# Interleaving the last query products and the first gathered tile's routing with the making of the gate matrix

## What was changed

The last pass is cut into twice as many units of half the size (in layer 0 one chunk for two tiles, in layer 1 two chunks for one tile). None of them is ahead of G any more. One unit's queries stand behind every `EVERY` pieces of G (6 in layer 0, 8 in layer 1), its key products two pieces later; ScalarE moves them at the matching pieces, and the last key products stand behind the last piece. VectorE searches the first gathered tile behind pieces 7, 15, 23 and 31 and takes its 13 routing steps one at a time, every 4 pieces from piece 36 in layer 0, every 2 from piece 34 in layer 1. The query weights' loads are placed between the stores of G. The third dense tile's pick transposes, their move and a wait move by a few places.

```diff
@@ -1401,10 +1401,10 @@
         self.ng, self.nd = len(self.GT), len(self.DT)
         self.SEQ = self.DT + [self.GT[0]] + self.GT[:0:-1]
         self.passes = [[p] for p in range(self.nd + 1)] + [list(range(self.nd + 1, self.nt))]
-        self.units = [(p, m, 4 // len(self.passes[p])) for p in range(self.nd + 2)
-                      for m in range(0, 2 * PH, 4 // len(self.passes[p]))]
+        self.size = [4] * (self.nd + 1) + [2 // len(self.passes[-1])]
+        self.units = [(p, m, self.size[p]) for p in range(self.nd + 2) for m in range(0, 2 * PH, self.size[p])]
         self.first = [[u[0] for u in self.units].index(p) for p in range(self.nd + 2)] + [len(self.units)]
-        self.ahead = 2 if layer == 0 else 0
+        self.every = 32 * self.nd // (len(self.units) - self.first[self.nd + 1])
         self.homes = [t for t in self.DT + self.GT] + ([4, 5] if layer == 1 else [])
         self.total = self.ng * PICKS
         self.early = 0
@@ -1446,10 +1446,15 @@
     KIND1 = NTX
     REST = first[nd + 1]
     SEARCH2 = NU - REST
-    CAND2 = [0, 2 * SEARCH2, 44]
+    CAND2 = [0, SEARCH2, 44]
     EXP_BLOCK = [0, CAND2[1] + 7, CAND2[2] + 7]
     CHUNKS = 16 * (nd + 2)
-    CHUNKS_AHEAD = min(CHUNKS, plan.chunks_done(REST + plan.ahead - 1) + 3)
+    CHUNKS_AHEAD = 16 * (nd + 1) + 3
+    EVERY = plan.every
+    ROUTE_EVERY = 4 if layer == 0 else 2
+    ROUTE_FROM = 32 // ROUTE_EVERY + 1
+    EXP_GATHERED = ROUTE_EVERY * (ROUTE_FROM + 6)
+    PER_UNIT = plan.size[-1]
 
     upto = plan.upto
 
@@ -1463,7 +1468,7 @@
         gelus = core.ring[:, 14336:14336 + 4 * nd * P].rearrange("p (a n) -> p a n", a=4)
         skT = work[:, 0:2048].rearrange("p (m n) -> p m n", n=KEYS)
         qT = work[:, 2048:3072].rearrange("p (a n) -> p a n", a=2)
-        sc2 = work[:, 3072:7168].rearrange("p (n x) -> p n x", x=512)
+        sc2 = work[:, 3072:7168].rearrange("p (n x) -> p n x", x=256)
         rows = work[:, 7168:9216].rearrange("p (a d) -> p a d", a=2)
         hotA = work[:, 7168:8704].rearrange("p (a t n) -> p a t n", a=HOTS, t=4)
         hotB = work[:, 8704:10240].rearrange("p (a t n) -> p a t n", a=HOTS, t=4)
@@ -1596,10 +1601,14 @@
                 load_u(j)
             for j in range(4):
                 load_v(j)
+            sent = CHUNKS_AHEAD
             for e in range(NE):
                 sp.wait_ge(S["Ge"], 4 * (e + 1))
                 sp.dma_start(gd[e], pieces[:, e % 2].rearrange("p j t -> p (j t)")).then_inc(s_piece[e % 2], 16)
-            for x in range(CHUNKS_AHEAD, CHUNKS):
+                while sent < CHUNKS and (sent - CHUNKS_AHEAD) // PER_UNIT * EVERY + EVERY <= 4 * (e + 1):
+                    load_wq(sent)
+                    sent += 1
+            for x in range(sent, CHUNKS):
                 load_wq(x)
             for i in range(2):
                 sp.wait_ge(s_piece[i], 16 * (NE // 2))
@@ -1790,17 +1799,24 @@
             if nd == 3:
                 gate_exp(2, pk[:, 0, 2])
             move_picks(1)
-            move_units(REST, REST + plan.ahead)
             weighted_hot(0)
             for d in range(nd):
                 for q in range(32):
-                    if d == 1 and q == 31 and nd == 3:
+                    if d == 1 and q == 0 and nd == 3:
                         move_picks(2)
                     if 32 * d + q + 1 < 32 * nd:
                         weighted_hot(32 * d + q + 1)
                     move_G(d, q)
-            move_units(REST + plan.ahead, NU)
-            gate_exp(nd, gate[:, 0])
+                    n = 32 * d + q
+                    if n % EVERY == EVERY - 1:
+                        move_q(REST + n // EVERY)
+                    if n % EVERY == 2 and n > EVERY:
+                        move_s(REST + n // EVERY - 1)
+                    if n == EXP_GATHERED:
+                        gate_exp(nd, gate[:, 0])
+            move_s(NU - 1)
+            if EXP_GATHERED is None:
+                gate_exp(nd, gate[:, 0])
             for i in range(2):
                 act.wait_ge(s_piece[i], 16 * (NE // 2))
             act.wait_ge(S["hspill"], 16 * nt)
@@ -2072,12 +2088,16 @@
             for d in range(nd):
                 for q in range(32):
                     hot(d, q)
-            search_pass(nd)
-            for step in range(13):
-                route_gathered(0, 0, nd, step)
+                    n = 32 * d + q
+                    if n % 8 == 7 and n // 8 < 4:
+                        search(first[nd] + n // 8)
+                    if n % ROUTE_EVERY == 0 and 0 <= n // ROUTE_EVERY - ROUTE_FROM < 13:
+                        if n == ROUTE_EVERY * ROUTE_FROM:
+                            found_wait(first[nd + 1] - 1)
+                        route_gathered(0, 0, nd, n // ROUTE_EVERY - ROUTE_FROM)
             for j in range(NB):
-                if j % 2 == 0 and j // 2 < SEARCH2:
-                    search(REST + j // 2)
+                if j < SEARCH2:
+                    search(REST + j)
                 for g in range(1, ng):
                     if 0 <= j - CAND2[g] < 13:
                         if j == CAND2[g]:
@@ -2165,8 +2185,14 @@
                 for a in range(3):
                     last = nc.tensor.transpose(bank[:, 4 + d % 2, a * P:(a + 1) * P], pk[:, d % 2, a, :], core.ident[:])
                 last.then_inc(S["tpk"], 1)
-                if d < 2:
-                    pe.wait_ge(S["pT"], d + 1)
+                pe.wait_ge(S["pT"], d + 1)
+
+            def rest_of_scores(n):
+
+                if n % EVERY == EVERY - 1:
+                    queries(REST + n // EVERY)
+                if n % EVERY == 1 and n > EVERY:
+                    key_scores(REST + n // EVERY - 1)
 
             def build_G(d):
                 for q in range(32):
@@ -2179,6 +2205,7 @@
                         last = nc.tensor.matmul(bank[:, n % 4, :].rearrange("p (j t) -> p t j", t=4)[:, t, :],
                                                 hotA[:, n % HOTS, t, :], hotB[:, n % HOTS, t, :], start=True, stop=True)
                     last.then_inc(S["G"], 1)
+                    rest_of_scores(n)
 
             def score_block(j):
                 pe.wait_ge(s_u[j % 4], 16 * (j // 4 + 1))
@@ -2216,17 +2243,15 @@
             for p in range(2, nd + 1):
                 score_units(first[p], first[p + 1])
             turn_picks(1, first[nd + 1])
-            if plan.ahead:
-                score_units(REST, REST + plan.ahead)
             pe.wait_ge(S["fT"], nt)
             pe.wait_ge(S["gated"], nt)
             build_G(0)
             if nd == 3:
-                turn_picks(2, REST + plan.ahead)
+                turn_picks(2, REST + 32 // EVERY)
             for d in range(1, nd):
                 build_G(d)
             pe.wait_ge(S["pT"], nd)
-            score_units(REST + plan.ahead, NU)
+            key_scores(NU - 1)
             pe.wait_ge(S["sc"], NU)
             score_block(0)
             score_block(1)
```

## What the kernel has to compute

```python
def one(xb):
    qh = (xb @ w_q).reshape(PEER_TOKENS, PEER_HEADS, 2, PEER_HALF)
    s = jnp.einsum('thpd,hpnd->thpn', qh, sub_keys).astype(jnp.float32)
    s1, i1 = lax.top_k(s[:, :, 0], PEER_TOPK)
    s2, i2 = lax.top_k(s[:, :, 1], PEER_TOPK)
    cand = (s1[..., :, None] + s2[..., None, :]).reshape(PEER_TOKENS, PEER_HEADS, PEER_TOPK * PEER_TOPK)
    sc, ci = lax.top_k(cand, PEER_TOPK)
    e = jnp.take_along_axis(i1, ci // PEER_TOPK, axis=-1) * PEER_N_KEYS + \
        jnp.take_along_axis(i2, ci % PEER_TOPK, axis=-1)
    gate = jax.nn.softmax(sc, axis=-1)
    ue, ve = u[e], v[e]
    act = jax.nn.gelu(jnp.einsum('thkd,td->thk', ue, xb).astype(jnp.float32), approximate=False)
    return jnp.einsum('thk,thkd->td', (gate * act).astype(ve.dtype), ve)
```

## Baseline

| | |
|---|---|
| time, median of 3 runs | 4443.82 us (4442.41 to 4448.77) |
| the profiled execution's own time, its span | 4453.44 us, 4451.4 us |
| mean granted TensorE clock in it | 0.939 of full speed |
| busy: PE / DVE / ACT / POOL | 3835.7 / 3085.2 / 1123.1 / 1616.2 us |
| HBM traffic over the span | 272 GB/s |
| L2179, G's products (PE), 1280 instructions | busy 187.6 us, idle before 80.7 us (ACT L1745) |
| L1745, weighting of the one-hots (ACT), 640 instructions | busy 218.1 us, idle before 0.8 us |
| L2198, values of the blocks (PE), 2560 instructions | busy 1199.3 us |

### Profiler output for the unedited kernel

How to read it: one execution, slowest core, us unless ns; L and a number is a source line. 1 busy time by engine, 2 the same in 40 slices (tenths; PEclk the granted TensorE clock), 3 DMA queues, 4 the chain that set the end, 5 groups by cost and what they waited for, 6 DMA issues and landing times. The chain is left out here.

```text
span 4451.4 us, 46833 instructions
## 1 busy us (share of the span) xinstructions
PE 3835.7 (86%) x16385; PEld 2566.4 (58%) x16385; DVE 3085.2 (69%) x5492; ACT 1123.1 (25%) x3328; POOL 1616.2 (36%) x1125
## 2 busy tenths in 40 slices
PE   6985679888789989999999996889868889888987
PEld 4875657568564444454444443676756556555654
DVE  5868778468789997797777762153888966666663
ACT  2324323112941111111111112231191111111111
POOL 4225457100015555465555542200002444444431
PEclk7997889999999999999999997989999999999998
DMA  3110046547359999999999991203548999999995
GB/s 129 58 47 1 1 155 200 183 139 231 161 201 406 414 415 408 420 412 419 417 418 416 412 380 53 91 1 106 166 189 334 414 418 416 419 414 417 419 416 201
DMA packets 350600, 1214.99 MB, mean 273 GB/s; under 512 B 24928, under 2 KB 164384, under 8 KB 263328
## 3 DMA queue, kind: packets, MB, share of 16 engines
q0 software_dynamic: 92160, 671.13, 36.1%
q1 hardware_dynamic: 254464, 527.25, 32.6%
q10 hardware_dynamic: 3744, 13.63, 0.8%
HBM read 1160.43 MB, written 51.48 MB: 272 GB/s over the span
## 5 line engine op out<-in xcount | busy, mean ns | idle before, releaser
L2198 PE MATMUL peer_bank<-h,peer_work 128*128 128x512 f32 x2560 | 1199.3, 617 | 183.4 <-POOL peer_work L1660 183.2
L1649 POOL DMA_INDIRECT ring<-in_uv,peer_idx x508 | 728.7, 1434 | 1391.1 <-DVE peer_idx L1968 974.9
L2198 PEld LDWEIGHTS peer_bank<-h,peer_work 128*128 128x128 f32 x2560 | 504.3, 198 | 761.0 <-issue 536.4
L2038 DVE CUSTOM_DVE_ANT_0 ring<-ring,peer_fb 128x1024 f32<-128x1024 f32 x508 | 655.7, 1291 | 41.6 <-DMA ring<-in_uv,peer_idx 40.2
L2189 PE MATMUL peer_bank<-peer_fTD,h 128*128 128x384 f32 (+1 forms) x2048 | 576.7, 435 | 14.5 <-DMA h<-in_uT 13.1
L2189 PE MATMUL peer_bank<-peer_fTD,peer_work 128*128 128x384 f32 (+1 forms) x2048 | 572.2, 433 | 0.0
L2010 DVE SCALAR_TENSOR_TENSOR peer_acc<-ring,peer_wts,peer_acc 128x1024 f32<-128x1024 f32 x313 | 424.0, 1355 | 209.2 <-ACT peer_wts L1722 209.0
L1660 POOL TENSOR_TENSOR peer_work<-ring,peer_work 128x384 f32<-128x384 f32 (+1 forms) x256 | 253.3, 990 | 766.1 <-ACT ring L1763 419.6
L2189 PEld LDWEIGHTS peer_bank<-peer_fTD,h 128*128 128x128 f32 x2048 | 391.5, 191 | 218.8 <-issue 60.4
L2189 PEld LDWEIGHTS peer_bank<-peer_fTD,peer_work 128*128 128x128 f32 x2048 | 389.2, 190 | 203.6 <-issue 61.8
L1763 ACT ACTIVATE ring<-peer_bank 128x384 f32<-128x384 f32 (+1 forms) x256 | 111.6, 436 | 1427.5 <-PE peer_bank L2189 1427.5
(11 more groups left out here) (288 smaller groups left out, 5112.2 us busy)
## 6 DMA issues: line engine op xcount, KB each, us to landing
h<-in_vb SPq DMA_DIRECT2D x256, 512.0 KB, 9.2
peer_work<-in_wqm SPq DMA_DIRECT2D x144, 512.0 KB, 4.4
h<-in_uT SPq DMA_DIRECT2D x128, 512.0 KB, 9.7
peer_work<-in_uT SPq DMA_DIRECT2D x128, 512.0 KB, 8.3
att_ada<-in_ada_w SPq DMA_DIRECT2D x40, 1024.0 KB, 5.1
gd<-ring SPq DMA_DIRECT2D x40, 1024.0 KB, 3.8
peer_work<-gd SPq DMA_DIRECT2D x16, 1536.0 KB, 32.8
peer_work<-gd SPq DMA_DIRECT2D x16, 1024.0 KB, 26.9
```

The lines of the kernel that those rows point to most:

```text
L1649: nc.gpsimd.indirect_dma_start(ring[plan.slot[p]], None, core.dram[f"uv{layer}"], bass.IndirectOffsetOnAxis(ap=idx[:, g % 2, k:k + 1], axi ...
L2038: nc.vector.tensor_tensor_reduce(u, u, fb[g % 2][:], 1.0, 0.0, ALU.mult, ALU.add, dots[:, g % 2, k:k + 1]).then_inc(S["dot"], 1)
L2198: last = nc.tensor.matmul(bank[:, 2 * d + half, :], W[:, j % 3, d * P:(d + 1) * P], v_slot[j % 4][:, half * 512:half * 512 + 512], start=( ...
```

## A guess before measuring

ScalarE was taken to pace the making of G. Layer 0 gains 62 us and pays about 63; layer 1 sets 28 plus 8 to 10 against 38: close to zero, so 4443 us, between 4418 and 4461.

## Measured

Run time stayed within half a per cent, up by 0.16%.

The changed kernel takes 4450.23 us (median of 20 runs, 4444.02 to 4458.45), the kernel before, in 20 runs beside it, 4442.76 us (4437.55 to 4450.79). The ratio is 1.0016, 95% interval 1.0009 to 1.0023: slower by about 7.4 us.

What follows compares the result with a forecast made beforehand.

Steps and rivals of the forecast that it cites:

- ScalarE sets the pace of G at 1.65 us per piece: While G is made: ScalarE's four weightings (1.37 us) and its move (0.68 us) overlap into one piece per 1.65 us.
- it would stand about 2.4 us behind the queries of each unit: In the making of G: ScalarE waits about 2.4 us per small unit for a query result asked for too early.
- The 50 us of it for the 16 units of layer 0: Layer 0, G: ScalarE's wait, its move and the key scores' move cost some 3.1 us per unit, 50 us for 16.
- VectorE's blocks would cost 5 to 10 us more in layer 0: Layer 0, G: searches (5 us) and one-hot steps (2.3 us) exceed VectorE's reserve of about 2 us: 5 to 10 us.
- in layer 1 the queries would cost 28 us and VectorE 8 to 10 us on top: Layer 1, G: eight units at 3.5 us each, 28 us, plus VectorE binding the second half, 8 to 10 us.
- its first gather would come 3 us earlier: Layer 1, behind G: the first gather, at 3383.9 us before, comes perhaps 3 us earlier.
- The step that missed: Layer 0, up to the first value product: gains 62 us of queries and pays about 63 us.
- the term of 3 to 5 us for the store and the load of G behind its last piece: Layer 0, behind G: its store and load, once hidden behind the queries, add 3 to 5 us before the first value product.
- the gain of the two units that stood ahead of G: Layer 0, ahead of G: two of eight query units, about 7.8 us of PE each, counted within the 62 us gained.
- the 55 to 60 us of the sum: Layer 0, making of G: 50 us for the 16 query units plus 5 to 10 us for VectorE's blocks.
- 38 us of queries: Layer 1, behind G: 38 us of queries taken away, set against 28 us of unit costs and VectorE's 8 to 10 us.
- The way to the faster side that was named: Making of G: ScalarE's waits overlap VectorE's blocks and fall to 1 us per unit, about 4415 us; faster 0.37.

Runs made afterwards that it cites:

- the second pair of profiles: The kernel before and the changed kernel, both unchanged, each profiled once more: 4446.97 us and 4462.59 us in one execution each.

## Looking back

### Why the change made the kernel slightly slower, and where the prediction missed

**The main cause of the outcome.** The change takes 47 us of queries (PE) and, beside them, some 50 us of search and routing (VectorE) from behind the making of the gate matrix G in layer 0, and two query units (15.6 us of PE, 6.8 us of which held up G) from ahead of it, and puts them into a stage whose pace is set by a third engine, ScalarE, that works one piece ahead and takes its instructions in the order given. In layer 0 the last product of G came 44 to 45 us later, counted from the layer's first one-hot, and the first gather at 218.6 and 219.5 us, where it was at 218.7 and 218.4 us before: nothing gained. G's own stretch on PE, from its first product to its last, grew from 159.5 to 210.5 us. The largest item is ScalarE standing behind the queries that it is to move, 15 waits with 39.0 us; with its weighting two pieces ahead instead of one these waits fell to 14.0 us, G's stretch by 16.2 us, and the kernel took 4431.9 us instead of 4450.2 us. In layer 1 the two halves weigh about the same and overlap: with only VectorE's search and routing spread G's stretch grew by 30.8 us, with only the queries spread by 24.2 us, with both by 32.9 us (104.4 to 137.3 us).

**What can make it slower rather than equal.** Behind G in layer 0, the load of G's first part and the first of six gathers now go out 0.8 us apart instead of 2.8 us, and the load lands after 23.7 and 23.1 us, where it took 12.4 and 15.2 us before; PE stands 15.1 us idle at the start of the block loop. In layer 1 they were 6.8 us apart and the load landed after 8.0 us; now they are 0.5 us apart and its first user, the product on GpSimd, waits until 23.2 us after its issue. That the gathers cause it is shown: with the first gather held back until the load was in, the load landed after 8.6 us. By the Trainium skill, "DMA: Bandwidth & Descriptors", section "Queues, rings and completion order", each DMA engine takes turns between the queues that have work, packet by packet; the trace agrees as far as it goes: while the load was on its way, the gathers' queue moved 6.29 MB and the queue of the load 2.26 MB. That the turns go by packet no run here shows. How much of the 7.4 us this late start is stays open: the run that undid it started the values 8.0 us earlier and the gathers 8.7 us later, and took 4447.5 us, with an interval that overlaps that of the changed kernel. In the traces the later start of the values, 12 to 14 and 9 us, has shrunk to about 5.7 us by the last value product, both layers added (mean of 2831.5 and 2838.9 us, against the mean of 2830.0 and 2829.0 us), near the 7.4 us between the medians; but these two profiles of the changed kernel differ by 7.4 us themselves.

**Why most of the late start does not show at the end.** While PE waits for G, the transfers do not stop. In layer 0 the DMA engines are fully busy from 220 us behind the first one-hot in both kernels (from 220 to 240 us: busy share 1.04 and 411 GB/s before, 1.02 and 401 GB/s changed), and in the loop they are busy for 0.98 of the time in every profile. In the variants that were run the loop ended earlier or later by about what had been moved more or less from 200 to 300 us: 393 GB/s and an end 16.7 us earlier with ScalarE two pieces ahead, 258 GB/s and an end 19.8 us later with only the queries spread, against 339 GB/s in the changed kernel. So the most likely reading is that the transfers bound the loop, and that the change gained nothing because it did not bring their full use forward. No run varied the transfers alone, so this reading is argued, not shown.

**Point by point.**

- That ScalarE sets the pace of G at 1.65 us per piece, and that it would stand about 2.4 us behind the queries of each unit: right, 2.6 us. The 50 us of it for the 16 units of layer 0: near, 47.6 us with the queries alone spread.
- That VectorE's blocks would cost 5 to 10 us more in layer 0: the whole change has 3.4 us more than the queries alone. Spread alone, the blocks cost 21.4 us, but together most of that falls into ScalarE's waits, so the halves don't add up. The number came near because the blocks were charged little, not because the overlap was seen.
- That in layer 1 the queries would cost 28 us and VectorE 8 to 10 us on top: 24.2 us alone and 8.7 us on top, near enough. That its first gather would come 3 us earlier: it came 6.6 us earlier.
- **The step that missed** is the start of the value products in layer 0, which was to stay where it was: 62 us of queries gained, about 63 us paid. It came 12 to 14 us later, and two terms of the sum are too favourable. The first is the term of 3 to 5 us for the store and the load of G behind its last piece. The queries behind G took 47.7 us of PE before (1258.9 to 1306.6 us), but the way from G's last product to the first value product shrank only from 61.5 to 31.1 us, and from 63.8 to 30.0 us in the second pair of profiles: 14 to 17 us were paid there. The forecast took the load at its old landing time and did not ask what else would be issued with it: before, the gathers' indices were ready only 1.6 us behind the load's issue in layer 0 (VectorE had waited 4.8 us for an exponential that ScalarE had behind its last query moves) and 5.7 us behind it in layer 1; with the routing done early, nothing held the gathers back. The second is the gain of the two units that stood ahead of G, 15.6 of the 62 us: only 6.8 us of it came out, since G's first one-hots are not there sooner and PE now stands idle 12.6 us for them. Against these stands that G's own stretch grew by 51.0 us, under the 55 to 60 us of the sum. In layer 1 the values started 9 us later, where the sum had no term for the load at all: 38 us of queries were taken from behind G, and the way from its last product to the first value product shrank by 24.0 us.
- By the sum a value start 12 to 14 and 9 us later would have made the kernel over 20 us slower. It became 7.4 us slower: that the forecast of 4443 us lay so near is in part luck, as the loop hid most of what the sum had missed. How much of the 7.4 us each term is by itself stays open.
- The way to the faster side that was named, ScalarE's waits shrinking to 1 us per unit for a time of about 4415 us, did not happen in the change. With ScalarE two pieces ahead the waits came to about that (14.0 us in 13) and the kernel took 4431.9 us: waits for VectorE, 25.2 us in layer 0, took over a part.
- That a later or earlier start of the block loop shows at its end was taken for granted. Where gathers and values both moved, it did, in layer 0 and against the first profile of the changed kernel: with ScalarE two pieces ahead the gathers came 16.2 us and the values 17.6 us earlier and the loop ended 16.7 us earlier; with only the queries spread the gathers came 35.8 us and the values 19.5 us later, and it ended 19.8 us later. Where the values alone moved, most of it was not passed on: from the kernel before to the changed one they came 12 to 14 us later with the gathers at the same time, and the loop ended 2.0 and 7.4 us later in the two pairs of profiles. With the gathers held back (values 8.0 us earlier, gathers 8.7 us later) the end did not move in layer 0 (0.1 us) and came 3.5 us earlier in layer 1. Two profiles of one kernel differ by up to 4.5 us there.

### What to carry to other kernels

These are lessons of one kernel. Idle time of an engine in a stage is room for other work if the pieces are no longer than the buffers' reserve and if the engine that sets the pace has no wait of its own in the new work; before spreading a block, write down for the pacing engine what it will stand behind, and give it one more piece of lookahead together with the change. Work taken from behind a stage uncovers what it hid: list the transfers that will now be issued together, and price them by how they land together, not by how they landed apart. Before counting the time of a block that is taken away from ahead of a stage, look whether another engine would make the stage wait anyway. Two spread blocks are not priced by their sum, since one's wait can hide the other's. Where the next loop keeps the DMA engines busy nearly all the time, ask of a change whether it brings their full use forward.

### What the runs showed of the hardware

A load of 1536 KB, in rows of 512 bytes, landed after 8.6 us with no gather beside it (the gathers held back), after 12.4 and 15.2 us with the first gather 2.8 us behind it, and after 23.7 and 23.1 us with the first gather 0.8 us behind; each gather brings 1 MB in rows of 8 KB. Between the two kernels, a first gather issued 2 us closer behind the load went with a landing 8 to 11 us later. In the block loop of layer 0 the 16 DMA engines were busy for 0.98 of the time at 395 to 397 GB/s in all eight profiles, and the end of the loop followed what they had moved from 200 to 300 us behind the first one-hot more closely than the start of the value products.
